# A two-layer conditioned mixer on 8 cores: the barrier behind the LoRA stage replaced by waits, and the first loads asked for ahead of the first barrier

## The diff under test

Layer by layer, the barrier between the LoRA stage and the main stage is gone on all five engines. TensorE waits for the LoRA up-weights (`lw`), for VectorE's two fills of zeros in `lw` (and, in layer 1, its two writes of `mv4`; `lset`), and for ScalarE's fourth write of `tw` (`loS`). ScalarE waits for `loE` (in layer 1 for `lset` too), VectorE for `loS` (in layer 1 for `mvT` too); GpSimd and SyncE wait for nothing there. The semaphore `modc0` is folded into `gsc`, so the waits for `gsc` count one more. The first four `w_ada` loads are issued by GpSimd before its constants' set-up and the first barrier, and the first three token tiles by SyncE before that barrier; the rest follows behind the barrier as it did.

```diff
@@ pe_E
         if pt == 0:
-            if si == 0:
-                e.wait_ge(S("lw"), 32 * (l + 1))
@@ pe_main
         pe_lora_down(e, l)
-        barrier(e, "pe")
+        e.wait_ge(S("lw"), 32 * (l + 1))
+        e.wait_ge(S("lset"), 4 * l + 2)
+        e.wait_ge(S("loS"), 4 * l + 4)
@@ act_mod, dve_mod
-        e.wait_ge(S("gsc"), l + 1)
+        e.wait_ge(S("gsc"), l + 2)
@@ act_main
         act_lora_down(e, l)
-        barrier(e, "act")
+        e.wait_ge(S("loE"), 4 * l + 4)
+        if l == 1:
+            e.wait_ge(S("lset"), 6)
@@ dve_input
-            S("adamm"), 8).then_inc(S("modc0"), 1)
+            S("adamm"), 8).then_inc(S("gsc"), 1)
@@ dve_gsc
-            e.wait_ge(S("modc0"), nmod)
+            e.wait_ge(S("gsc"), nmod)
@@ dve_lora_down
-        e.memset(m.lw[64:128, 0, :], 0.0)
-        e.memset(m.lw[0:64, 1, :], 0.0)
+        e.memset(m.lw[64:128, 0, :], 0.0).then_inc(S("lset"), 1)
+        e.memset(m.lw[0:64, 1, :], 0.0).then_inc(S("lset"), 1)
...
             e.scalar_tensor_tensor(out=m.mv4[:, 1:W], in0=EB[:, 0:W - 1], scalar=col(1, CMU_MV), in1=m.tmp[0][:, 1:W],
-                                   op0=ALU.mult, op1=ALU.add)
+                                   op0=ALU.mult, op1=ALU.add).then_inc(S("lset"), 1)
             e.scalar_tensor_tensor(out=m.mv4[:, 0:1], in0=m.cy[:, 1:2], scalar=col(1, CMU_MV), in1=m.tmp[0][:, 0:1],
-                                   op0=ALU.mult, op1=ALU.add)
+                                   op0=ALU.mult, op1=ALU.add).then_inc(S("lset"), 1)
@@ dve_main
         dve_lora_down(e, l)
-        barrier(e, "dve")
+        e.wait_ge(S("loS"), 4 * l + 4)
+        if l == 1:
+            e.wait_ge(S("mvT"), 1)
@@ pool_input
-    def pool_input(e):
-        for cg in range(8):
+    def pool_input(e, cgs):
+        for cg in cgs:
             if cg >= 3:
                 e.wait_ge(S("adamm"), cg - 2)
             for j in range(4):
                 e.dma_start(out=wch[cg % 3][:, j, :], in_=w_ada[0, cg * 4 + j]).then_inc(S("wch%d" % (cg % 3)), 16)
+        if 0 in cgs:
+            return
         load_tile(e, M[0].dw[0], w_in[0, LO0 // 128], "loW")
@@ pool_main
         if l == 0:
-            e.wait_ge(S("gsc"), 1)
+            e.wait_ge(S("gsc"), 2)
...
             load_item(e, it)
-        barrier(e, "pool")
@@ pool_program
+        pool_input(e, range(0, 1))
         pool_setup(e)
         barrier(e, "pool")
-        pool_input(e)
+        pool_input(e, range(1, 8))
@@ sp_main
-        barrier(e, "sp")
@@ sp_program
             e.dma_start(out=cols[l], in_=cols_in[l]).then_inc(S("cl2"), 16)
+        for tt_ in range(3):
+            e.dma_start(out=xt[tt_], in_=x_in[tt_ * 128:(tt_ + 1) * 128, :]).then_inc(S("xt%d" % tt_), 16)
         barrier(e, "sp")
-        for tt_ in range(16):
+        for tt_ in range(3, 16):
```

## The program it belongs to

```python
for l in range(2):
    mod = silu(c) @ w_ada[l] + b_ada[l]
    shift, scale, gate = split(mod, 3)
    h = rmsnorm(x, g_pre[l]) * (1 + scale) + shift
    proj = h @ w_in[l]                       # (2048, 2048) @ (2048, 10368)
    u_a, z_a, shifted, gate_a, gate_b = split(proj)
    y_a = pooling mixer of u_a, windows 2/4/8/16, times silu(z_a)
    xs = token_shift(shifted, mu_shift[l])   # z + (previous token - z) * mu
    r, k, v, z_b, w_lo, a_lo = split(xs)     # w_lo, a_lo: 64 columns each
    decay = f(w0 + tanh(w_lo) @ w_decay_up); a = sigmoid(a0 + a_lo @ w_aaa_up)
    if l == 1: v is mixed with layer 0's v by token_shift(h @ w_mv_down) @ w_mv_up
    y_b = RWKV-7 state recurrence over r, decay, k, v, a, normalised, times silu(z_b)
    out = (sigmoid(gate_a) * (y_a @ w_br_a) + sigmoid(gate_b) * (y_b @ w_br_b)) @ w_out[l]
    x = x + gate * rmsnorm(out, g_post[l])
```

## Baseline

| what | value |
|---|---|
| time, median of 3 runs | 4188.49 us (4185.6 to 4189.99) |
| profiled execution, its own time | 4177.53 us |
| span of the profiled core (core 6) | 4176.0 us |
| spans of the other cores | 4152.6 to 4173.6 us |
| mean granted TensorE clock, per core | 0.941 to 0.949 |
| PE busy | 3538.4 us (85%) |
| DVE busy | 2640.8 us (63%) |
| ACT busy | 1647.8 us (39%) |
| chain of waits, share of the span | PE 64%, DVE 13%, ACT 9%, issue 6%, DMA 5%, POOLq 1% |
| one `w_ada` or `w_in` load | 512 KB written (f32 read, bf16 written); `w_in` lands 5.9 us after its issue in the median |
| one `x` load | 1024 KB, median 9.3 us to landing |

### Its profile

One profiled execution on the slowest core, in us unless ns is written; L12 is line 12 of the kernel. 1 busy time (PEld: TensorE's weight loads), 2 busy tenths in 40 slices (PEclk: granted clock), 3 DMA queues, 4 the chain that ended last, 5 costly groups with the idle time before them and its releaser, 6 DMA issues.

```text
span 4176.0 us, 109753 instructions; the slowest of 8 cores (4152.6 to 4176.0 us)
## 1 busy us (share of the span) xinstructions
PE 3538.4 (85%) x45300; PEld 1796.3 (43%) x45300; DVE 2640.8 (63%) x6512; ACT 1647.8 (39%) x3302; POOL 200.1 (5%) x347
## 2 busy tenths in 40 slices
PE   2498888899999999997898978877788888888788
PEld 2244444345445454443344434444444444444333
DVE  4457777766666666662465774777777677676345
ACT  2434444444444444441001433544455554554001
POOL 1000000000000000001000000000000000000010
PEclk9699999999999999998999989999999999999899
DMA  9812111133343434336856443212222223222783
GB/s 215 159 28 46 33 39 37 30 72 71 74 84 72 80 68 89 67 74 132 177 105 159 142 118 67 38 32 51 41 49 52 44 52 54 47 52 55 148 163 141
DMA packets 177298, 339.57 MB, mean 81 GB/s; under 512 B 17920, under 2 KB 126752, under 8 KB 168352
## 3 DMA queue, kind: packets, MB, share of 16 engines
q0 software_dynamic: 75696, 170.81, 25.6%
q1 hardware_dynamic: 88624, 149.16, 11.6%
q10 hardware_dynamic: 12480, 12.58, 1.0%
HBM read 431.96 MB, written 71.32 MB: 121 GB/s over the span
## 4 chain that ended last, share of the span: by engine, by line
PE 64%; DVE 13%; ACT 9%; issue 6%; DMA 5%; POOLq 1%; another core or an unknown queue 1%; ACTq 1%; DVEq 0%; POOL 0%; SPq 0%
PE pb L106 45%; PE pF L106 9%; PE pR L106 8%; DMA big<-w_ada 2%; ACT big L1149 2%; ACT big L1147 2%; DMA big<-yabT 2%; DVE big L1625 2%; PE pR L109 1%; ACT big L1074 1%; POOLq L533 1%; DVE big L1606 1%; ACT big L1073 1%; ACTq L1238 1%
## 5 line engine op out<-in xcount | busy, mean ns | idle before, releaser
L106 PE MATMUL pb<-big 128*128 128x512 bf16 (+3 forms) x10608 | 2499.3, 382 | 240.2 <-ACT big L1151 63.3
L106 PEld LDWEIGHTS pb<-big 128*128 128x128 bf16 (+1 forms) x10608 | 952.0, 99 | 1347.2 <-issue 280.5
L106 PE MATMUL pR<-big 64*64 64x64 bf16 (+1 forms) x13080 | 498.8, 206 | 137.1 <-DVE big L1457 60.9
L106 PE MATMUL pF<-big 64*64 64x64 bf16 (+2 forms) x16104 | 606.3, 211 | 2.2 <-issue 1.4
L106 PEld LDWEIGHTS pR<-big 64*64 64x64 bf16 (+1 forms) x13080 | 324.3, 111 | 438.3 <-issue 253.3
L106 PEld LDWEIGHTS pF<-big 64*64 64x64 bf16 (+1 forms) x16104 | 387.3, 110 | 203.5 <-issue 78.8
L1411 DVE TENSOR_TENSOR big<-pF,big 128x512 bf16<-128x512 f32 x256 | 176.4, 689 | 234.7 <-PE pF L106 234.3
L1073 ACT ACTIVATE big<-pF 128x512 bf16<-128x512 f32 x256 | 152.3, 595 | 385.8 <-PE pF L106 385.8
L1606 DVE TENSOR_TENSOR big<-big 128x512 f32<-128x512 f32 x224 | 154.9, 692 | 178.5 <-ACT big L1156 130.9
L1184 ACT ACTIVATE big<-pb 128x512 f32<-128x512 f32 x240 | 143.6, 598 | 223.5 <-PE pb L106 222.9
L1074 ACT ACTIVATE big<-pR 128x512 bf16<-128x512 f32 x320 | 189.5, 592 | 91.7 <-PE pR L106 91.7
(11 more groups left out here) (216 smaller groups left out, 3552.7 us busy)
## 6 DMA issues: line engine op xcount, KB each, us to landing
big<-w_in POOLq DMA_DIRECT2D x162, 512.0 KB, 5.9
big<-w_ada POOLq DMA_DIRECT2D x96, 512.0 KB, 8.5
big<-x SPq DMA_DIRECT2D x32, 1024.0 KB, 9.3
sgT<-big SPq DMA_DIRECT2D x192, 128.0 KB, 2.1
big<-sgT SPq DMA_DIRECT2D x192, 128.0 KB, 5.7
big<-w_out POOLq DMA_DIRECT2D x32, 512.0 KB, 24.2
xmid<-big SPq DMA_DIRECT2D x16, 1024.0 KB, 5.9
yabT<-big SPq DMA_DIRECT2D x96, 128.0 KB, 1.9
```

The costliest lines, as they stand in the source:

```text
L106: return self._carry(self.e.matmul(out, lhsT, rhs, start=start, stop=stop))
```

## A guess before measuring

The prediction took transfers to bound the input stage and TensorE the layers behind. Input stage 5, layer 0's LoRA stage 5.4 and layer 1's 0.2 us sum to 10.6 us, giving 4178 us, range 4172 to 4186.

## Measured

New time over old: 0.9962, so close to no change.

The changed kernel took 4172.2 us (median of 5 runs, 4167.19 to 4178.67) against 4188.49 us before: ratio 0.9962, 95% interval 0.9948 to 0.9977, so 16.3 us or 0.39% faster. The forecast was 4178 us, 10.6 us faster, in a range of 4172 to 4186. In some executions the cores of one die, or of both, run at a lower granted clock and take some per cent longer; all ratios are taken without them.

A forecast was written before the change was run, and what follows sets the result against it.

The forecast's parts named there:

- The input stage is limited by its transfers, and the stream starts some 8 us sooner: Input stage: transfer share 0.15 in the first 10 us; asking for weights from about 2.5 instead of 10.60 us starts transfers earlier.
- GpSimd's drain waits for its own four loads, so the first barrier opens near 25 us instead of 10: First barrier: four 0.5 MB loads and three 1 MB token tiles at 240 GB/s take 21 us, delaying its opening.
- Net gain 5 us, as the stream runs dry for 3 us: Input stage: of some 8 us head start, about 5 us stay, as engines run dry about 3 us at the late barrier.
- Layer 0's barrier costs TensorE 5.4 us, and the wait is GpSimd's: End of layer 0's LoRA stage: TensorE, idle 8.65 us, can go on near 197.9 instead of 203.32 us.
- the first projection hides the rest of the late load: Behind layer 0's LoRA stage: the first projection covers what remains of GpSimd's late load; no separate size given.
- Layer 1 gives 0.2 us: End of layer 1's LoRA stage: of 1.99 us idle, 0.2 us comes back; new waits still end with VectorE's last write.
- The layers behind are limited by TensorE and pass the shift on: Stages behind the two changed places: TensorE is the limit, so the summed 10.6 us reaches the end.
- The feared way to a slower kernel: Input stage: late first barrier makes token tiles the limit, 15 us lost against 5.6 gained, 4198 us; slower given 0.04.

## Review

### Why the prediction was right, and which term was too small

The main cause of the measured 16.3 us is the removal of the barrier behind layer 0's LoRA stage, and the early loads come second. With layer 0's barrier alone removed, the mean span of a die's four cores, over the dies of at most 4190 us, fell by 14.0 us (10.5 to 17.1); with the early loads alone it fell by 2.5 us (-6.4 to +1.8, an interval that holds zero).

Before layer 0's main stage both parts did what was forecast. In the changed kernel that stage starts at 192.6 instead of 202.1 us in the mean of the cores: the input stage gives 4.8 us, and TensorE's idle time at the barrier falls by 4.9 us, from 8.2 to 3.3. The rest came with the removal of layer 0's barrier and was not in the sum. Of its 14.0 us only 4.7 stand before the main stage. In the one profiled execution of that kernel 5.7 us more lie in layer 1's main stage, 1416.7 against 1422.4 us, where TensorE spent 151.6 instead of 175.5 us at a granted clock of 0.5, its 1.2 GHz. The other 3.6 us the traces do not place.

The stages of single traces do not add up closely. In the changed kernel's, the start is 9.5 us sooner and layer 1's main stage 5.6 us shorter, but the mean span only 8.9 us: some 2 us went back in layer 1's LoRA stage and some 3 us in layer 0's main stage, whose length differs by 16 to 19 us from core to core.

The forecast, 10.6 us, was 5.7 us short, and 4172.2 us lies only 0.2 us inside the range of 4172 to 4186. That it held was luck in this: the gain that filled the gap was in no term.

Point by point:

- *The input stage is limited by its transfers, and the stream starts some 8 us sooner.* Right in kind, and too large. The first load is issued at 1.57 instead of 10.60 us, and the transfer share of the first 10 us rose from 0.15 to 0.64, but by 18 us the transfer engines had been busy for only 6.1 us more than before on core 6 (6.9 us in the mean of the cores).
- *GpSimd's drain waits for its own four loads, so the first barrier opens near 25 us instead of 10.* Right: 24.65 us. With the signal moved ahead of the loads, it opened at about 10.4 us. Missed was a second holder: the columns that VectorE needs landed 13.2 us after their issue instead of 2.9, and its drain came at 20.6 us. The Trainium skill, "DMA: Bandwidth & Descriptors", section "Issuing engines are not separate DMA queues", says that transfers started by the scalar, sync or gpsimd engine run on the same 16 DMA engines and interleave; by these two numbers the trace agrees.
- *Net gain 5 us, as the stream runs dry for 3 us.* The last conditioning product starts 4.8 us sooner in the mean (6.9 us in another execution of the same loads), so the size was right there, but by luck: the head start was taken too large, and the dry stretch did not come. The transfer share was 0.94 and 0.99 around the late barrier, and the lead of 6.1 us was still 5.9 us behind it. With the barrier opened at 10.4 us that product started at 158.9 us, between the 159.8 and 157.7 us of the two kernels with the late barrier. Between the lead of 6.9 us and the 4.8 us some 2 us are not accounted for.
- *Layer 0's barrier costs TensorE 5.4 us, and the wait is GpSimd's.* Right. Its idle time went from 8.2 to 3.3 us. With the barrier kept and only GpSimd's drain put ahead of its last load, it went to 3.8 us, and the mean span of a die's cores fell by 4.6 us. The Trainium skill, "PSUM — Partial Sum Buffer", section "Engine vs sequencer instructions", says that a drain "waits for the engine to go fully idle". The trace agrees and shows how far this reaches on GpSimd: it had issued its load at 195.23 us and its drain held the barrier until 203.2 us. That the first projection hides the rest of the late load held on seven cores; on the eighth TensorE waited 0.74 us for it.
- *Layer 1 gives 0.2 us.* Wrong in sign, if small: TensorE's idle time there was 2.0 and is 2.1 us. In the kernels without this barrier the LoRA weights also arrive 2 us later behind their issue, and there SyncE's first load of the main stage, no longer held back, is asked for 0.49 us ahead of them. With layer 1's barrier alone removed, the mean span of a die's cores fell by 2.3 us, with an interval that holds zero (-5.9 to +1.5).
- *The layers behind are limited by TensorE and pass the shift on.* This is the step that left the sum too small: 10.6 us against 16.3. What came out at the end was not the shift. Layer 0's barrier removed alone started its main stage 4.7 us sooner, and the mean span of a die's cores fell by 14.0 us (10.5 to 17.1). The early loads alone started it 7.3 us sooner, and that span fell by 2.5 us (-6.4 to +1.8), though in the one profiled execution of them the four cores of one die ended 6.8 us sooner. One thing that changed in the later stages is the granted clock. Behind the same 1.90 us of idle time in layer 1's main stage, 44 products took 1.36 us where the granted clock averaged 0.72 over 6 us, and 0.96 us where it was 1.00. The early start is not what does it: with the early loads alone layer 1's main stage took 1424.2 us, and with the barrier kept and its drain moved 1419.1 us. Nor is it layer 1's own barrier: without it alone, 1420.5 us. Keeping layer 0's drains and waits but not the meeting of the engines gave 1421.3 us in the one trace taken, which speaks for the missing instructions. The timed executions of that kernel lean to the missing meeting: the span fell by 11.5 us (6.7 to 15.9), more than the 4.2 us of the earlier start, and not clear of the 14.0 us without the instructions. How a barrier removed at 200 us changes the clock's stretches at 3200 us stays open.

The feared way to a slower kernel, token tiles becoming the limit of the input stage behind the late barrier, did not come about: the last conditioning product still waited for its weights (6.77 us of idle time before it on core 6, 6.83 before), and started 4.8 us sooner.

### What to carry to other kernels

Before taking a barrier away, see whose drain opens it: here GpSimd's drain waited until its own load had landed, and putting the drain and its signal ahead of the load gave back 4.6 us with the barrier kept. See also what it held back: without layer 1's barrier another engine's load came in ahead of the one that TensorE waits for. Loads hoisted ahead of a first barrier hold it in the same way, which cost nothing measurable here, as the transfers stayed busy; count a head start by the busy time of the transfer engines (6 to 7 us), not by the time of issue (9 us). Do not count on a shift at the start to come out at the end one for one: 4.7 us came out as 14.0, and 7.3 us as 2.5 with an interval that ends at 6.4. So measure each part of a change alone, over many executions. How much of a TensorE-bound stage runs at the lower clock can move by as much as the removed stall: compare the granted clock stage by stage over all cores before the rest of a gain is put down to anything.

### What the runs showed of the hardware that was not expected

- In layer 1's main stage TensorE's time at a granted clock of 0.5 was 170.8 to 177.9 us in the mean of the cores for four kernels with layer 0's LoRA barrier instructions in place, 163.6 us with layer 1's barrier alone gone, and 151.6 to 163.5 us for the four kernels without layer 0's; the stage took 1419.1 to 1424.2, 1420.5 and 1415.3 to 1417.5 us. Each is one profiled execution, and single cores of the two groups overlap (145 to 185 and 142 to 181 us).
- Two 93 KB loads of columns, issued from 0.9 us behind the first of four 0.5 MB weight loads and ahead of three 1 MB token tiles, took 13.2 us to land in the median instead of 2.9.
- GpSimd's drains took up to 27.05 us in the changed kernel, while SyncE's, with its own loads in flight, had a median of 7 ns.
